# A fused decoder layer on eight cores: shift passes between units, modulation panels and output loads asked for in another order

### What is the reference?

```python
mod = (silu(c) @ w_ada + b_ada).reshape(n, 6, 1, 2048)
sh_m, sc_m, gt_m, sh_f, sc_f, gt_f = [mod[:, i] for i in range(6)]
h = rms(x, g_mix) * (1 + sc_m) + sh_m
b_gate, c_gate, hc, u, v, ga, gb = split(h @ w_in)
z = c_gate * hc
ya = b_gate * causal_conv3(concat(prefix, z), w_conv)
v = rms(gelu(v), g_v)
yb = gelu(u) * (tril(w_sg) @ v + b_sg)
merged = sigmoid(ga) * (ya @ w_pa) + sigmoid(gb) * (yb @ w_pb)
x = x + gt_m * (merged @ w_out)
h2 = rms(x, g_ffn) * (1 + sc_f) + sh_f
gate, up = split(h2 @ w_ffn_in)
x = x + gt_f * ((silu(gate) * up) @ w_ffn_out)
return rms(x, g_final)
```

### What was edited?

The passes of the shift are reordered to 3, 2, 0, 1. The pass for panel 3 stays before the fifth panel, with its column pass; the others stand between the units of the fifth panel. ScalarE, in the place of VectorE, copies the results to `biasT`, and its and VectorE's work in that stretch is reordered to match. The two modulation panels of the merge's last step are moved behind the w_pab panels 2 and 8 (steps 1 and 4). GpSimd asks for the first w_out panel ahead of the panels 4 and 5 instead of behind them. Six of the eight pieces of x each wait for a unit of the output projection.

```diff
-BIAS = [("bias", no) for no in range(4)]
+BIAS = [("bias", no) for no in (3, 2, 0, 1)]
...
     for pp in range(8):
-        add("w_in", 20 + 2 * pp, 1)
-        add("w_pab", 2 * pp)
-        add("w_in", 21 + 2 * pp, 1)
+        add("w_in", 20 + 2 * pp, 1 if pp < 7 else 0)
+        add("w_pab", 2 * pp, 1 if pp in (1, 4) else 0)
+        add("w_in", 21 + 2 * pp, 1 if pp < 7 else 0)
         add("w_pab", 2 * pp + 1)
...
+    def bias_rows(no):
+        rows(("bias", no), K.shT, early[no])
+        pend.append(lambda: ada_columns(("bias", no)))
+
     pe.wait_ge(*K.dved.after(("sh", 7)))
-    for no in range(4):
-        if no == 1:
-            for k in (14, 15):
-                by_channel(names4, pan4, k, "hT")
-            K.panel_end[n4] = ("A", 1, 3, 2)
-        rows(("bias", no), K.shT, early[no])
-        flush()
-        pend.append(lambda no=no: ada_columns(("bias", no)))
+    bias_rows(3)
     K.panel_end[n3] = ("ada", ("bias", 3))
+    for k in (14, 15):
+        by_channel(names4, pan4, k, "hT")
+    K.panel_end[n4] = ("A", 1, 3, 2)
     flush()
...
-            group(("A", 2, j), K.evD, pan, i, K.hT[:, :, 2:TH], KC, TT)
-            flush()
+            if jp == 1:
+                unit(("A", 2, j, 0), K.evD, pan, i, K.hT[:, :, 2:TH], KC, TT[0][0], TT[0][1])
+                flush()
+                if bias_left:
+                    bias_rows(bias_left.pop(0))
+                unit(("A", 2, j, 1), K.evD, pan, i, K.hT[:, :, 2:TH], KC, TT[1][0], TT[1][1])
+                flush()
+                if bias_left:
+                    bias_rows(bias_left.pop(0))
+                unit(("A", 2, j, 2), K.evD, pan, i, K.hT[:, :, 2:TH], KC, TT[2][0], TT[2][1])
+                flush()
+            else:
+                group(("A", 2, j), K.evD, pan, i, K.hT[:, :, 2:TH], KC, TT)
+                flush()
...
+    def bias(no):
+
+        act.wait_ge(*K.full.after(("mod", ("bias", no))))
+        act.copy(out=K.biasT[:, 2 * no:2 * no + 2, :], in_=PS[:, 7, 0:64].rearrange("p (c r) -> p c r", r=32)[:, :, 0:NR]).then_inc(
+            *K.actd.done(("bias", no)))
+
+    rows(("bias", 3))
     c_block(3)
-    for no in range(4):
-        rows(BIAS[no])
-    for j in (2, 0, 1):
+    bias(3)
+    rows(("bias", 2))
+    c_early(2)
+    bias(2)
+    for no in (0, 1):
+        rows(("bias", no))
+        bias(no)
+    new_state(3)
+    new_state(2)
+    for j in (0, 1):
         c_early(j)
...
     load(to_out() - n_panel[0])
+    load(1)
     pool.wait_ge(*K.dved.after(("merged", 13)))
     for i in (4, 5):
         pool.dma_start(out=K.wo[:, i - 4, :], in_=I["w_out"][i], max_dma_last_dim=MAXD).then_inc(*K.wos[i].done("w", 16))
-    load(4)
+    load(3)
...
+        if i >= 2:
+            sp.wait_ge(*K.full.after(("out", 2 * i - 4, 2)))
         sp.dma_start(out=K.x1[:, 2 * i:2 * i + 2, :], in_=I["xT"][:, 2 * i:2 * i + 2, 2:TH]).then_inc(*K.xrs[i].done("x", 16))
```

More of the change, by code:

```diff
@@ L334, in ada_columns @@
         ins.then_inc(*K.full.done(("mod", p)))
-        reader7[:] = [(K.modv, p)]
+        reader7[:] = [(K.actd, p) if p in BIAS else (K.modv, p)]
     def tick(what, i):
@@ L440, in tensor_program @@
         ada_columns(p)
+    bias_left = [2, 0, 1]
+    def bias_rows(no):
+        rows(("bias", no), K.shT, early[no])
+        pend.append(lambda: ada_columns(("bias", no)))
     pe.wait_ge(*K.dved.after(("sh", 7)))
-    for no in range(4):
-        if no == 1:
-            for k in (14, 15):
-                by_channel(names4, pan4, k, "hT")
-            K.panel_end[n4] = ("A", 1, 3, 2)
-        rows(("bias", no), K.shT, early[no])
-        flush()
-        pend.append(lambda no=no: ada_columns(("bias", no)))
+    bias_rows(3)
     K.panel_end[n3] = ("ada", ("bias", 3))
+    for k in (14, 15):
+        by_channel(names4, pan4, k, "hT")
+    K.panel_end[n4] = ("A", 1, 3, 2)
     flush()
@@ L748, in c_early @@
         g = EARLY.index((0, j, [2, 4, 0][j]))
-        act.wait_ge(*K.modv.after(("bias", g // 2)))
+        act.wait_ge(*K.actd.after(("bias", g // 2)))
         act.activation(out=K.zbuf[:, j, 0:1026], in_=K.part[:, EARLY[g][2], 0:1026], func=AF.Identity,
                        bias=K.biasT[:, g, 0:1]).then_inc(*K.actd.done(("c", j)))
-    c_block(3)
-    for no in range(4):
-        rows(BIAS[no])
-    for j in (2, 0, 1):
+    def bias(no):
[3 more added lines that the diff above has]
+    rows(("bias", 3))
+    c_block(3)
+    bias(3)
[8 more added lines that the diff above has]
+    for j in (0, 1):
         c_early(j)
-    for j in (3, 2, 0, 1):
+    tick("w_in", 5)
+    for j in (0, 1):
         new_state(j)
-    tick("w_in", 5)
     for jp in (2, 3):
@@ L824, in scalar_program @@
             tick("w_in", 20 + 2 * pp + which // 2)
+            tick("w_pab", 2 * pp + which // 2)
     def square(name, m):
@@ L1020, in vector_program @@
         h_sample(2 * p - 15)
[L1022 to L1026, removed]
     wcv = K.cpa[:, W_CONV:W_CONV + 24].rearrange("p (j k) -> p j k", k=3)
@@ L1034, in early @@
         row = EARLY[g][2]
-        dve.wait_ge(*K.modv.after(("bias", g // 2)))
+        dve.wait_ge(*K.actd.after(("bias", g // 2)))
         dve.wait_ge(*(K.evD if g == 7 else K.evA).after(("raw", g, 2)))
@@ L1117, in vector_program @@
     z_late(3)
-    for no in range(4):
-        bias(no)
     z_early(2)
     conv(2)
+    ya_late(2)
     conv(3)
-    for j in (2, 3):
-        ya_late(j)
+    ya_late(3)
+    tick("w_in", 5)
     for j in (0, 1):
@@ L1428, in sync_program @@
         sp.dma_start(out=K.xT[:, 4 * q:4 * q + 4, :], in_=I["xT"][:, 4 * q:4 * q + 4, :]).then_inc(*K.xts[q].done("x", 16))
-    sp.wait_ge(*K.full.after(("ada", BIAS[0])))
+    sp.wait_ge(*K.full.after(("ada", ("bias", 0))))
     sp.dma_start(out=K.gvB, in_=bass.AP(I["g_v"].tensor, 0, [[0, 128], [1, CD]])).then_inc(*K.p["p_gv"].done("g", 16))
```

### What does the profiler show before the change?

One profiled execution on the slowest core, in us unless ns is written; L12 is line 12 of the kernel. 1 busy time (PEld: TensorE's weight loads), 2 busy tenths in 40 slices (PEclk: granted clock), 3 DMA queues, 4 the chain that ended last, 5 costly groups with the idle time before them and its releaser, 6 DMA issues.

```text
span 1937.9 us, 30431 instructions; the slowest of 8 cores (1919.5 to 1937.9 us)
## 1 busy us (share of the span) xinstructions
PE 1850.9 (96%) x12428; PEld 1154.9 (60%) x12428; DVE 484.8 (25%) x1019; ACT 320.2 (17%) x579; POOL 128.1 (7%) x189
## 2 busy tenths in 40 slices
PE   3597999999999999899999999999999999999997
PEld 1354665566666666566666666666666666666664
DVE  0401631242111111245401102221012310110346
ACT  4333111411111111114510110000100001001121
POOL 0100011000000000100000000000000000000000
PEclk8798999999999999999999999999999999999998
DMA  9999673556666666984165664443342444434604
GB/s 246 156 149 164 121 131 70 98 118 116 114 119 116 110 109 110 173 218 77 31 123 101 107 108 88 74 79 66 66 74 52 83 79 76 74 66 75 123 1 185
DMA packets 54552, 205.66 MB, mean 106 GB/s; under 512 B 3664, under 2 KB 6224, under 8 KB 53904
## 3 DMA queue, kind: packets, MB, share of 16 engines
q0 software_dynamic: 45824, 174.07, 51.4%
q1 hardware_dynamic: 8160, 29.27, 4.4%
q10 hardware_dynamic: 432, 0.37, 0.1%
HBM read 367.92 MB, written 9.84 MB: 195 GB/s over the span
## 4 chain that ended last, share of the span: by engine, by line
PE 91%; DMA 7%; DVE 1%; issue 1%; ACT 0%; POOL 0%; DVEq 0%; SPq 0%; ACTq 0%; POOLq 0%
PE PS L297 83%; DMA ring<-w_ada 4%; PE PS L487 3%; PE PS L381 2%; DMA ring<-w_out 1%; PE PS L316 1%; DMA R<-xT 1%; DMA ring<-w_in 1%; PE PS L332 1%; DVE R L1344 0%; PE PS L559 0%; PE PS L360 0%; PE PS L503 0%; DVE SCR L1268 0%; POOL ring L1375 0%
## 5 line engine op out<-in xcount | busy, mean ns | idle before, releaser
L297 PE MATMUL PS<-R,ring 128*128 128x363 bf16 (+2 forms) x9664 | 1505.6, 318 | 0.8 <-ACT R L867 0.8
L297 PEld LDWEIGHTS PS<-R,ring 128*128 128x128 bf16 x9664 | 942.6, 98 | 547.3 <-issue 9.2
L1293 DVE TENSOR_TENSOR R<-PS,MISC 128x363 bf16<-128x363 f32 (+1 forms) x132 | 70.8, 536 | 572.7 <-PE PS L297 572.7
L880 ACT ACTIVATE MISC<-PS 128x363 f32<-128x363 f32 (+1 forms) x132 | 62.2, 473 | 662.5 <-PE PS L297 662.5
L1216 DVE TENSOR_TENSOR R<-PS,R 128x363 f32<-128x363 f32 (+1 forms) x96 | 51.3, 534 | 289.5 <-PE PS L297 288.9
L297 PE MATMUL PS<-R 128*128 128x363 bf16 (+1 forms) x768 | 121.2, 318 | 0.0
L1240 DVE SCALAR_TENSOR_TENSOR R<-PS,modT,R 128x363 f32<-128x363 f32 x128 | 76.3, 596 | 155.9 <-PE PS L297 148.0
L297 PEld LDWEIGHTS PS<-R 128*128 128x128 bf16 x768 | 75.1, 98 | 43.3
L822 ACT ACTIVATE R<-PS 128x363 f32<-128x363 f32 (+1 forms) x96 | 45.5, 474 | 307.8 <-PE PS L297 297.9
L1375 POOL DMA_DIRECT2D ring<-w_fi x44 | 31.4, 714 | 608.8 <-PE PS L297 482.0
L1375 POOL DMA_DIRECT2D ring<-w_ada x48 | 34.8, 724 | 527.9 <-PE PS L297 274.2
(11 more groups left out here) (139 smaller groups left out, 677.9 us busy)
## 6 DMA issues: line engine op xcount, KB each, us to landing
ring<-w_ada POOLq DMA_DIRECT2D x48, 1024.0 KB, 10.2
ring<-w_fi POOLq DMA_DIRECT2D x44, 1024.0 KB, 8.0
ring<-w_in POOLq DMA_DIRECT2D x33, 1024.0 KB, 10.0
R<-xT SPq DMA_DIRECT2D x4, 2180.0 KB, 22.7
R<-xT SPq DMA_DIRECT2D x8, 1088.0 KB, 44.0
ring<-w_pab POOLq DMA_DIRECT2D x16, 512.0 KB, 10.8
ring<-w_fo POOLq DMA_DIRECT2D x8, 1024.0 KB, 7.9
ring<-w_fm POOLq DMA_DIRECT2D x8, 768.0 KB, 7.6
```

Source lines behind the costliest of these rows:

```text
L297: ins = pe.matmul(PS[:, b, 0:n], lhsT=pan[:, k, i * 128:(i + 1) * 128], rhs=rhs[:, k, o0:o0 + n], start=k == 0, stop=k == nk - 1)
L880: act.activation(out=K.sg[:, j % 2, o0:o0 + n], in_=PS[:, K.bank_of[("gate", j, t)], 0:n], func=AF.Silu).then_inc(*K.evA.done(("gate", j, t)))
L1293: dve.tensor_tensor(out=K.actb[:, slot, o0:o0 + n], in0=PS[:, K.bank_of[("up", j, t)], 0:n], in1=K.sg[:, j % 2, o0:o0 + n], op=ALU.mult).t ...
```

### How long did it take before?

| what | value |
|---|---|
| time, median of three runs | 1940.0 us |
| profiled execution, its own time | 1939.41 us |
| its span (slowest core, core 4) | 1937.9 us |
| spans of the eight cores | 1919.5 to 1937.9 us |
| TensorE busy | 1850.9 us (96%) |
| VectorE / ScalarE busy | 484.8 us (25%) / 320.2 us (17%) |
| software DMA queue (weights) | 174.07 MB, 51.4% of 16 engines |
| TensorE waits for modulation panels | 22.9 us in 7 waits |
| TensorE waits for the first output panel | 5.4 us in 1 wait |

### What happened to the run time?

About level: a run takes 0.3% less time than it did.

The change made the kernel faster by 0.3%: 1932.9 us (median of 12 runs) against 1939.0 us, ratio 0.997 with a 95% interval of 0.9955 to 0.9984, or about 6 us (3 to 9 by the interval). In some runs of either kernel (two of the 12 after) the cores of one die ran at a lower clock, and ratios leave those out.

What follows compares the result with a forecast made beforehand. TensorE, busy for 96% of the span, was taken to bound the kernel, leaving only idle stretches and low-clock matmuls to win. 3.9 + 6.8 - 3 = 7.7 us off 1940 gave 1932 us, range 1925 to 1940.

Steps and rivals of the forecast that it cites:

- the price: In the merge: two moved modulation panels leave the next w_in panel some 9 us; two stalls of 1 to 2 us, -3 us.
- the shift's passes: Between fourth and fifth panels: 2.0 us gained from passes put between units, about 1.9 us from low clock avoided; sum 3.9 us.
- A rival: For the shift's part alone: the stretch falls, but a later wait takes it back; 1939 us, ratio 1.000; no chance given.
- The output projection: At its first panel: asked for about 9 us earlier, it saves the 5.4 us wait and 1.4 us of low clock, 6.8 us.
- VectorE's work: Across the change: vector and scalar work stays hidden; no term in the sum.
- The far end of the range: In the merge: two w_in panels landing 28 us after request stall about 19 us each, near 1967 us; slower by over 2%: 0.02.

### Why was the prediction right?

The measured time, 1932.9 us, is 0.9 us from the 1932 forecast, and three of the four mechanisms at work were the ones named. That it came so close is partly luck: the price was undersized by almost 3 us, a gain of about 1 us was not foreseen, and the two gains that were came out a little larger. The main cause of the gain is the shift's passes: on all eight cores the stretch from the end of the fourth panel to the first v matmul fell from 116.1 us (median) to 112.2. With that part of the change and VectorE's new order in the merge, but the panels, requests and x as before, the ratio was 0.9976. With the loads' part and VectorE's order, but the shift as before, it was 0.9986. The intervals of the two overlap (0.9961 to 0.9992 and 0.9977 to 0.9995), so it is the traces that show which part is the larger. The rest is mostly a swap: the change removes a wait for the first output panel and brings two stalls in the merge.

- *The shift's passes: 3.9 us forecast, 3.9 measured in the traces* (4.3 on the late cores, those that run behind their neighbour and set the time). The forecast was 2.0 us of thin passes put between the units and 1.9 us of low clock avoided. The traces of before separate the two. On core 2 the granted clock stayed at 1.00 from the end of the fourth panel on, and the stretch took 114.4 us: 2.2 more than after, for the thin passes. On five cores it was low for a while and the stretch took 116.1, on two it was low for twice as long and it took 117.7: about 1.7 us each time. After the change TensorE has 0.4 us between the fourth panel's matmuls and the fifth's, and on the slowest core the granted clock is 1.00 from 181.8 to 198 us, where it was 0.58 from 193.4 to 197.4 before. A rival was that this time would be waited away later. As a whole it was not: the ratio of 0.9976 has an interval of 0.9961 to 0.9992. The wait for w_out was one or two us longer in that run (6.4 to 7.1 us), as long as in a run of the kernel before with the pieces of x alone (6.5 to 7.3 us).

- *The output projection: 6.8 us forecast, about 7 measured on the cores that wait.* On the slowest core the first output panel landed 10.5 us after its request in place of 27.8, and the wait of 4.3 to 6.0 us on four cores is gone. Those cores' way from the first output matmul to the end went from 1125.8 us in the mean to 1124.0, some of it the low clock behind the wait. The forecast gave the credit to two edits together, the earlier request and the later pieces of x; the runs separate them. The pieces of x alone left waits of up to 7.3 us, and the change without the pieces had none. What removed the wait is the request: the first panel ahead of two others, and slots that come free earlier. With the modulation panels back in the last step, the second output panel came 4.2 to 6.3 us late instead, on all eight cores.

- *The price in the merge: 3 us forecast, 5.8 measured on the late cores.* This is the term that was mis-sized. The two stalls came where forecast, at the w_in panels behind the moved modulation panels. On the slowest core the first of these is asked for 8.4 us before TensorE needs it and lands 10.3 us after the request, where the forecast had about 9 and 9.8. The stalls are 1.8 to 2.6 us each, not 1 to 2, and make 4.2 to 4.9 a core, 4.5 in the mean. The rest is the low clock, which the forecast left out here though it had counted it for the w_out wait. It came behind three of the eight stalls, both on core 3 and one on core 5, and cost about 1.7 us each (a group of 48 matmuls took 9.24 us and not 7.56); the stalls of cores 0 and 7, of up to 2.61 us, had none. From the first v to the first output matmul the four late cores took 506.5, 509.1, 507.7 and 505.9 us, 507.3 in the mean. The other cores, which wait 0.7 us at most there, took 502.1, and cores without a stall in the runs with the panels elsewhere 501.4 or 501.5.

- *VectorE's work: hidden, said the forecast; about 1 us of it was not.* Before, TensorE waited 0.96 us in the merge for VectorE to take a modulation panel's result, on all eight cores. VectorE's new order there removes the wait: it was never run alone, but the wait is gone in all six kernels that have it and stands in both that lack it. Without that wait, cores that wait for no panel take 501.4 or 501.5 us from the first v to the first output matmul in place of 502.7.

- *The sum.* On the late cores the shift gives 4.3 us, the output projection about 7 and VectorE's order 1.2, and the price is 5.8: 6.7 us, near the 6 measured. The traces bear the sum out: all but the shift lies on the way from the first v matmul to the end, which went from 1633.9 us (mean of four) to 1631.3, so 2.6 us, as the run without the shift's part gave (ratio 0.9986, 2.7 us).

- *The far end of the range*, w_in panels landing as late as 28 us, did not come.

How much a better place for the two panels is worth in time is not settled: with them ahead of the merge the ratio was 0.9951 (0.9937 to 0.9966), an interval that overlaps that of the change. The traces show that the merge's stalls go and that one of 1.5 to 2.2 us takes their place further ahead.

### What carries over to other kernels?

In a ring of panels, work out for each panel how much work lies between the last use of its slot and its own first use; a short panel put in behind another short one shrinks that, and if it falls below the time to landing TensorE stalls, however idle the transfers are on average (here 8.4 us against 10.3, with the weights' queue at 51% of the engines' time over the span). A stall of some us can bring the low clock behind it too: here three of eight did, at about 1.7 us each, so the price is a range and not a number. A late panel is mended by when it is asked for, and the panel behind it must then be looked at as well, since the wait can pass to it. And a run that is to show one part of a change has to be compared with the whole difference between the two kernels: a single line in VectorE's loop was worth about 1 us here and was in both parts.

### What did the runs show of the hardware?

Which cores wait was not expected. Taking the cores as neighbours (0 and 1, 2 and 3, 4 and 5, 6 and 7), in the kernel before and in the changed one the core of each four couples that ended the fourth panel later was the one that waited longer: core 1 (185.3 us) for w_out and core 0 (176.8) not; after, core 0 (185.0 us) for w_in and core 1 (177.2) not. The same held in all runs but the one in which all eight waited for the second output panel. The panels that are waited for land later on the core that runs behind: after, the two w_in panels of the merge took 10.0 to 10.8 us to land on the late cores and 7.8 to 8.8 on the others, and the first w_out panel 10.0 to 10.5 and 7.8 to 8.4 (before, 26.7 to 28.4 and 20.4 to 22.4). So the cores that already run behind are also the ones that stall. The Trainium skill's "HBM Reference", section "Specifications (TRN2)", says that the two cores of a memory domain share its bandwidth. That would fit; the traces do not show which cores share a domain, and no run here changes which cores run together, so the cause was not shown.

The clock fell after some short waits and not after others: behind a wait of 2.07 us on core 3 the granted clock was 0.50 for the next 3 us, its level of 1.2 GHz, and behind 5.36 us in the kernel before it was 0.51; behind 2.30 and 2.61 us on core 0 it stayed at 1.00. The Trainium skill's "TensorE: Matmul & The Clock Gate", section "Part 1: The HAM clock gate", says that the low clock is the default and that activity lifts it. The trace agrees as to the two levels, 0.50 behind a wait and 1.00 in the dense stretches (0.61 is a stretch with some of both); why the longer waits of core 0 left the clock alone is not shown.
